# Sample states on SyncE's queue, with units paired across row groups and four cast buffers

**Profile.** How to read it: one execution, slowest core, us unless ns; L and a number is a source line. 1 busy time by engine, 2 the same in 40 slices (tenths; PEclk the granted TensorE clock), 3 DMA queues, 4 the chain that set the end, 5 groups by cost and what they waited for, 6 DMA issues and landing times.

```text
span 2137.0 us, 38712 instructions; the slowest of 8 cores (2124.5 to 2137.0 us)
## 1 busy us (share of the span) xinstructions
PE 1978.0 (93%) x12058; PEld 968.7 (45%) x12058; DVE 1160.1 (54%) x2947; ACT 770.4 (36%) x1480; POOL 206.3 (10%) x385
## 2 busy tenths in 40 slices
PE   4689799998999999979999899999999999997996
PEld 2334344444444444434444344444555555454554
DVE  3546354664356656447556657655354665656223
ACT  1334232432245435324334334443122545542111
POOL 0100011011111122111111111111000000000000
PEclk9899899999999999989999999999999999998998
DMA  8986799888775889888565765666453233332332
GB/s 185 209 211 156 191 225 228 216 195 232 211 219 174 218 199 232 189 225 257 193 201 205 214 220 187 211 223 195 156 130 127 81 104 100 109 117 87 114 116 97
DMA packets 128645, 382.37 MB, mean 179 GB/s; under 512 B 19872, under 2 KB 21920, under 8 KB 128416
## 3 DMA queue, kind: packets, MB, share of 16 engines
q1 hardware_dynamic: 86128, 255.09, 36.2%
q0 software_dynamic: 42320, 124.80, 27.5%
HBM read 334.88 MB, written 104.60 MB: 206 GB/s over the span
## 4 chain that ended last, share of the span: by engine, by line
PE 82%; DVE 7%; issue 4%; DMA 4%; ACT 2%; SPq 1%; DVEq 0%; POOL 0%; ACTq 0%; POOLq 0%
PE pb L842 38%; PE pb L1207 13%; PE pb L893 10%; PE pb L904 5%; DVE hT L1856 2%; PE pb L1235 2%; PE pb L1233 2%; PE pb L1047 1%; PE pb L1032 1%; PE pb L935 1%; PE pb L1172 1%; PE pb L947 1%; DMA xT<-xTp 1%; PE pb L1198 1%; PE pb L1036 1%
## 5 line engine op out<-in xcount | busy, mean ns | idle before, releaser
L842 PE MATMUL pb<-hT,wf 128*128 128x512 bf16 x2816 | 649.0, 380 | 1.2 <-DVE arF L1882 0.6
L842 PEld LDWEIGHTS pb<-hT,wf 128*128 128x128 bf16 x2816 | 266.8, 98 | 303.6 <-issue 14.9
L1207 PE MATMUL pb<-arF,wf 128*128 128x512 bf16 x1408 | 324.8, 381 | 6.8 <-DMA wf<-wt 6.8
L893 PE MATMUL pb<-wl,hT 128*128 128x512 bf16 x1024 | 241.2, 384 | 1.4 <-DVE arL L1563 0.8
L1207 PEld LDWEIGHTS pb<-arF,wf 128*128 128x128 bf16 x1408 | 132.9, 98 | 158.2 <-issue 14.6
L842 PE MATMUL pb<-hT,wl 128*128 128x512 bf16 x800 | 192.8, 389 | 8.1 <-DVE arL L1557 2.6
L1887 DVE TENSOR_TENSOR xT<-pb,xT 128x512 f32<-128x512 f32 x128 | 88.5, 691 | 168.8 <-PE pb L1207 168.3
L1451 ACT ACTIVATE sq<-xT 128x512 bf16<-128x512 f32 x152 | 90.0, 624 | 211.0 <-PE pb L1164 94.9
L893 PEld LDWEIGHTS pb<-wl,hT 128*128 128x128 bf16 x1024 | 97.9, 99 | 114.9 <-issue 11.9
L1376 ACT ACTIVATE arL<-pb,arL 128x256 bf16<-128x256 f32 (+1 forms) x256 | 98.5, 469 | 113.2 <-DVE arL L1714 108.4
L1921 DVE SCALAR_TENSOR_TENSOR arG<-arG,pb 128x512 f32<-128x512 f32 x128 | 87.8, 686 | 69.5 <-PE pb L1235 68.5
(11 more groups left out here) (197 smaller groups left out, 2405.9 us busy)
## 6 DMA issues: line engine op xcount, KB each, us to landing
wl<-wbd SPq DMA_DIRECT2D x123, 512.0 KB, 5.6
wf<-wbd SPq DMA_DIRECT2D x120, 512.0 KB, 4.2
wf<-wbd SPq DMA_DIRECT2D x96, 352.0 KB, 3.5
arG<-st_in POOLq DMA_DIRECT2D x128, 256.0 KB, 4.4
srs<-arG POOLq DMA_DIRECT2D x128, 256.0 KB, 4.2
wl<-wt POOLq DMA_DIRECT2D x41, 512.0 KB, 9.0
wbd<-wl SPq DMA_DIRECT2D x41, 512.0 KB, 10.0
wf<-wt POOLq DMA_DIRECT2D x40, 512.0 KB, 10.2
```

Of the source, the lines that this page charges most:

```text
L842: ins = e.matmul(bk[:, :n], unit[:, kc, cols], h[:, kc, :n], start=kc == 0, stop=kc == KC - 1)
L893: ins = e.matmul(bk[:, :], src[:, kc, c0:c0 + 128], unit[:, kc % 4, :], start=kc == 0, stop=kc == KC - 1)
L1207: ins = e.matmul(bk[:, :], unit[:, f, :], AFF["aT"][:, f, :], start=f == 0, stop=f == FH - 1)
```

**Timings so far.**

- median of three runs: 2139.48 us
- the profiled execution: its time, its span: 2138.01 us, 2137.0 us
- TensorE busy: 1978.0 us (93% of the span), 12058 matmuls
- VectorE, ScalarE, GpSimd busy: 1160.1, 770.4, 206.3 us
- share of the chain that ended last: TensorE 82%, VectorE 7%, issue 4%, DMA 4%
- state loads and stores, 128 each of 256 KB: landing 4.4 and 4.2 us after issue (medians)
- first and last state query matmul: 265.9 and 1488.3 us

**Task.**

```python
def step(s, qkv):                      # once for a sample sequence: chunk = 8
    qc, kc, vc = qkv
    scores = jnp.einsum('bihd,bjhd->bhij', qc, kc) * intra[None]
    o = jnp.einsum('bhij,bjhe->bihe', scores, vc)
    o = o + jnp.einsum('bihd,bhde->bihe', qc, s) * q_decay[None, :, :, None]
    s = s * chunk_decay[None, :, None, None] + jnp.einsum('bjhd,bjhe->bhde', kc * k_decay[None, :, :, None], vc)
    return s, o
...
ys, ss = retention_mixer(hs, pos_s, state_ret[r], xs.shape[1], *rw)   # ss is returned
```

**Patch.** The loads and stores of the states move from GpSimd's queue to SyncE's. The 16 sequences are taken in pairs b and b + 8, whose rows lie two groups of 32 rows apart, and TensorE does the query matmuls of both units of a pair one after the other, then the key matmul of each. Four cast buffers stand in place of two. The part of the constants that holds the sample mask (128 KB) leaves the second constant load and is loaded late, into the arena of layer 1. The order tables of all engines are replaced (left out here, but for the queue of GpSimd).

```diff
-        arG = sb("arG", [128, 9984], BF16)
+        arG = sb("arG", [128, 10880], BF16)
...
-        G1 = ... ("S0h", [2, 512], BF16) ...
+        G1 = ... ("S0h", [4, 512], BF16) ...
...
+        def state_unit(n):
+            j, a, w = n % (NB * 2) // 4, n // 2 % 2, n % 2
+            return n // (NB * 2), j + 8 * w, a
...
             for n in range(NU):                                   # pe_states
-                h, b, a = n // (NB * 2), n // 2 % NB, n % 2
-                g, r = b // 4, b % 4
-                rows = slice(32 * g, 32 * g + 32)
+                h, b, a = state_unit(n)
...
-                q.wait_ge(cas, n)
-                e.matmul(o[rows, :], G1["Qz"][:, a, r, rows], G1["S0h"][:, n % 2, :], start=False, stop=r == 3 and a == 1)
+                if n % 2 == 0:
+                    q.wait_ge(cas, n + 1)
+                    for m in (n, n + 1):
+                        _, b, a = state_unit(m)
+                        r, rows = b % 4, slice(b // 4 * 32, b // 4 * 32 + 32)
+                        e.matmul(o[rows, :], G1["Qz"][:, a, r, rows], G1["S0h"][:, m % 4, :], start=False, stop=r == 3 and a == 1)
+                    h, b, a = state_unit(n)
+                r, rows = b % 4, slice(b // 4 * 32, b // 4 * 32 + 32)
                 bk = bank_of(q, GR, ("pk", n), g_free)
                 e.matmul(bk[:, :], G1["KZ"][rows, r, a * 128:(a + 1) * 128], gq[rows, 512:1024], start=True, stop=True).then_inc(*g_full(("pk", n)))
...
                 q.wait_ge(s0d[n % NR], n)                         # act_states, cast(n)
-                if n >= 2:
-                    q.wait_ge(g_full, ("pk", n - 2))
+                if n >= 4:
+                    q.wait_ge(g_full, ("pk", n - 4))
...
-        def pool_states(q):
+        def state_transfers(q):
...
-                h, b, a = n // (NB * 2), n // 2 % NB, n % 2
+                h, b, a = state_unit(n)
...
-            e.dma_start(out=cb[:, 256:CB_N], in_=cb_d[:, 256:CB_N]).then_inc(*cb2d(0))
+            e.dma_start(out=cb[:, 256:CB_MSM], in_=cb_d[:, 256:CB_MSM]).then_inc(*cb2d(0))
...
+            e.dma_start(out=A1["msm"][:, :], in_=cb_d[:, CB_MSM:CB_N]).then_inc(*msd(0))
...
-            "pool": {"L": load_first(pool, "L"), "F": load_first(pool, "F"), "G": pool_states(pool), "X": pool_misc(pool)},
-            "sp": {"L": load_again(spq, "L"), "F": load_again(spq, "F"), "X": sp_misc(spq), "S": sp_sample(spq), "Y": sp_out(spq)},
+            "pool": {"L": load_first(pool, "L"), "F": load_first(pool, "F"), "X": pool_misc(pool)},
+            "sp": {"L": load_again(spq, "L"), "F": load_again(spq, "F"), "G": state_transfers(spq), "X": sp_misc(spq), "S": sp_sample(spq), "Y": sp_out(spq)},
...
     "pool": (
+        "X2 L9 F5 L23 F35 L9 F40 X3 "
```

More of the change, by code:

```diff
@@ L38 @@
     "pe": (
[22 rows of a table removed]
[22 rows of a table added]
     ),
     "act": (
[13 rows of a table removed]
[13 rows of a table added]
     ),
     "dve": (
[23 rows of a table removed]
[22 rows of a table added]
     ),
     "pool": (
-        "X2 L9 F5 L20 G3 L3 G5 F2 G1 F13 G1 F2 G2 F3 G1 F7 G1 F3 G1 F5 G3 L1 G1 L4 G3 L1 G2 L1 G2 L1 G2 L1 G33 F1 G1 F2 G2 F2 G4 F2 G2 F2 G2 F3 G2 F2 G2 F3 G2 "
-        "F2 G2 F3 G2 F2 G2 F3 G2 F2 G2 F3 G2 F2 G2 F3 G2 F2 G2 F1 G161 X2 "
+        "X2 L9 F5 L23 F35 L9 F40 X3 "
     ),
     "sp": (
[4 rows of a table removed]
[9 rows of a table added]
     ),
@@ L380, in build_program @@
         cf = sb("cf", [128, CF_N], F32)
-        cb = sb("cbt", [128, CB_N], BF16)
+        cb = sb("cbt", [128, CB_MSM], BF16)
         sp = sb("sp", [128, SP_N], F32)
@@ L425, in build_program @@
                           ("KcT", [NB, 128], BF16), ("qz", [NB * 2 * 8 * DS], BF16), ("oTs", [8, NS], BF16), ("kTs", [NS], BF16),
-                          ("vs", [128], BF16), ("ss", [4, 256], F32)])
+                          ("vs", [128], BF16), ("ss", [4, 256], F32), ("msm", [512], BF16)])
         XE = arL[:, UT_AT:UT_AT + 2 * KC * TT].bitcast(F32).rearrange("p (k t) -> p k t", k=KC)
@@ L434, in build_program @@
                           ("kTs", [2, NS], BF16)])
-        G1 = layout(arG, [("uTs", [16, NS], BF16), ("S0", [NR, 512], F32), ("S0h", [2, 512], BF16), ("Qz", [2, 4, NS], BF16),
+        G1 = layout(arG, [("uTs", [16, NS], BF16), ("S0", [NR, 512], F32), ("S0h", [4, 512], BF16), ("Qz", [2, 4, NS], BF16),
                           ("KZ", [4, 256], BF16), ("gq", [1664], BF16)])
@@ L703, in build_program @@
         s1d = [sig(f"st_S0{s}", [n for n in range(NU) if n % NR == s], 16) for s in range(NR)]
-        kcd, vcd = sig("ld_Kc", [0], 16), sig("ld_Vc", [0], 16)
+        kcd, vcd, msd = sig("ld_Kc", [0], 16), sig("ld_Vc", [0], 16), sig("ld_msm", [0], 16)
         outd = sig("st_out", ["ks0", "vs0"] + [("srp", h) for h in H4] + ["kp", "vp"] +
@@ L1101, in attention @@
                             q.wait_ge(kce, i // 2)
+                            q.wait_ge(msd, 0)
                             for u in range(2):
                                 stp = 248 - 8 * (i * 4 + half * 2 + u)
-                                msk = cb[:, CB_MSM:CB_MSM + 2 * stp].rearrange("p (a s) -> p a s", a=2)[:, :, 0:128]
+                                msk = A1["msm"][:, 0:2 * stp].rearrange("p (a s) -> p a s", a=2)[:, :, 0:128]
                                 e.matmul(bk[:, u * 256:u * 256 + 256].rearrange("p (a s) -> p a s", a=2), ident, msk, start=u == 0, stop=False)
@@ L1240, in pe_states @@
                     for i in range(4):
-                        ins = e.transpose(tb[:, i * 128:(i + 1) * 128], G1["S0h"][:, (n + 1) % 2, i * 128:(i + 1) * 128], ident)
+                        ins = e.transpose(tb[:, i * 128:(i + 1) * 128], G1["S0h"][:, (n + 1) % 4, i * 128:(i + 1) * 128], ident)
                     ins.then_inc(*g_full(("gt", h)))
@@ L1474, in cast @@
                 q.wait_ge(s0d[n % NR], n)
-                if n >= 2:
-                    q.wait_ge(g_full, ("pk", n - 2))
-                if n % 32 <= 1 and n >= 32:
+                if n >= 4:
+                    q.wait_ge(g_full, ("pk", n - 4))
+                if n % 32 <= 3 and n >= 32:
                     q.wait_ge(g_full, ("gt", n // 32 - 1))
-                e.activation(out=G1["S0h"][:, n % 2, :], in_=G1["S0"][:, n % NR, :], func=AF.Copy, bias=0.0, scale=1.0).then_inc(*cas(n))
+                e.activation(out=G1["S0h"][:, n % 4, :], in_=G1["S0"][:, n % NR, :], func=AF.Copy, bias=0.0, scale=1.0).then_inc(*cas(n))
             for n in range(NU):
@@ L1929, in dve_states @@
                     q.wait_ge(gon, h)
-                    e.tensor_tensor(out=G1["S0h"][:, (n + 1) % 2, :], in0=G1["S0"][:, n % NR, :], in1=gq[:, 1024:1536], op=ALU.mult).then_inc(*ggt(h))
+                    e.tensor_tensor(out=G1["S0h"][:, (n + 1) % 4, :], in0=G1["S0"][:, n % NR, :], in1=gq[:, 1024:1536], op=ALU.mult).then_inc(*ggt(h))
                     yield
@@ L2008, in pool_misc @@
             e.dma_start(out=A1["Kc"][:, :, :], in_=ck.rearrange("b k c -> k b c")).then_inc(*kcd(0))
+            yield
+            e.dma_start(out=A1["msm"][:, :], in_=cb_d[:, CB_MSM:CB_N]).then_inc(*msd(0))
             yield
```

**Outcome.** The edit cost 0.72% of the run time.

The changed kernel takes 2154.88 us (median of 16 runs) against 2139.57 us for the kernel before on the same chips: 1.0072 of it, with a 95% interval of 1.0050 to 1.0094.

What follows compares the result with a forecast made beforehand. TensorE was taken to bound the kernel, busy 1978.0 us of a span of 2137.0 us. Pairing 6.4 + 8, waits 4, less a price of 3, made about 15 us saved: 2124 us, between 2100 and 2145.

Steps and rivals of the forecast that it cites:

- The pairing term: TensorE's paired query matmuls: 6.4 us saved by fewer changes of shape, 8 of 13.8 us by running at once.
- the price: SyncE's queue: waits for state stores now stand ahead of weight reloads there; 3 us charged.
- The strongest way to the slower side: SyncE's queue: state stores hold back weight reloads; a tenth of 419.3 us reaching TensorE gives 2163 us.
- The waits term: TensorE's waits for the constant load (8.5 us) and first loads of weights (6.8 us): 4 of 15 us saved.

**Why the prediction was wrong.**

**The cause.** The changed kernel was forecast at 2124 us, from 2100 to 2145, and took 2154.9. The change made TensorE's work 17.9 us shorter and put 33.1 us of gaps and low clock into it. Two stretches of the new order tables (the tables that fix how each engine's work is interleaved) account for most: with two casts moved back behind feed-forward activations in ScalarE's order, and nothing else, the changed kernel took 2142.8 us instead of 2154.9; with the old tables in place behind the states alone, 2144.9 us; with both, 2132.8 us, which is 0.9968 of the kernel before. Neither stretch is about how TensorE works on a state.

**The pairing term was right in kind and too small.** It was put at 64 x 0.1 us for a change of shape saved, and 8 of a possible 13.8 us for two query matmuls at once. Together that is 14.4 us. The two run at once, 3 ns apart (median over all pairs); the work fell by 17.9 us with the change and by 19.0 us with the pairing alone in the kernel before, which took 2127.6 us against 2140.1. The Trainium skill, TensorEngine Tiling (Array Packing), section Tiling Modes, says that different tiles can run matmuls in parallel and that a change of tiling mode drains the engine. The trace agrees with the first, 3 ns from start to start for the two column groups; about 0.1 us beside the 0.216 us of columns at each change of shape fits the second, though no run shows that a drain is what takes it.

**The step that failed was the price.** The prediction charged 3 us, for weight reloads that might be held up behind state stores in SyncE's queue. Reloads did not matter: TensorE waited for them 1.0 us at most on any core. What it left out is that the order tables were new. They were put at nothing, without a reason, though they decide which instruction stands behind which wait; two stretches of them cost 22 us. In the first, four cast buffers let a cast (the copy of a state unit to bf16, on ScalarE) be placed early, and the cast of unit 4 was placed about 200 us ahead of its query, while its load was still on the way. ScalarE waited 12.2 us at it, the activation that would have freed TensorE's bank waited behind it, and TensorE stood 7.9 us and then worked at a granted clock of about 0.5. The Trainium skill, Perfetto Trace Analysis, section Per-engine timelines, calls ScalarE strictly first in, first out; the trace agrees: the cast that ScalarE waited for starts at 294.61 us and the activation behind it at 295.15 us. In the second, behind the states, TensorE's waits in a norm and in the first feed-forward matmuls are no longer covered by other work: 19.7 us of gaps on an average core there, 13.9 us with the old tables back.

**SyncE's queue was not the culprit under the new order.** The strongest way to the slower side was seen in stores that hold up weight reloads there. A store did hold the queue up (14.7 us, ahead of unit 4's load), but what came late was a state load and not a weight reload, and it reached TensorE only by the cast that was placed too early. With the states put back on GpSimd's queue and all else as changed, the kernel took 2170.1 us, 15 us more: TensorE then waited 18.2 instead of 3.2 us for casts. The move alone, under the old order, was not run.

**The waits term brought about 2 of its 4 us, and not for its reason.** 4 of 15 us were taken from a shorter constant load and from first loads of weights freed from GpSimd's queue. The wait for the constants went from 8.5 to 9.3 us on the slowest core though the load shrank by 128 KB. That for first loads of feed-forward weights went from 6.8 to 5.3 us there, and from 6.1 to 3.9 us as a mean of the eight cores; with the states back on GpSimd's queue it was 2.6 us, so the freed queue isn't what shortened it. The changed kernel was 5.2 us ahead of the kernel before after 107 us of work and had lost it again by 236 us; with the states back on GpSimd's queue it was 4.6 us ahead and with the pairing alone 0.7 us, so this lead too came with the new order.

**What stays open.** One thing is the 5 us between the change with both edits and the pairing alone: the work is the same and the gaps differ by 0.8 us, but 8.7 us more go to the lower clock (48.5 against 39.8 us), most of it among the states, and no run shows why the same sum of gaps cost more there. The other is the 6.5 us of gaps that came with the pairing alone, of which key matmuls that wait for their one bank are only 0.9 us (means of the eight cores).

**What to carry to other kernels.**

A new order of work is a change of its own and wants its own term: look at what stands behind each wait on an in-order engine, and above all at work placed early that waits for a transfer. A buffer more lets work start earlier; it doesn't make it ready, and work that is early without need blocks what is urgent behind it. When a bundle of changes comes out slower, split off the part that shortens the bottleneck's own work first: here it was worth 12.6 us alone.

**What the runs showed of the hardware.**

Two query matmuls of 512 columns whose outputs lie in different groups of 32 rows took 0.33 us together, the time of one. A gap of TensorE can cost more than its length: between before and after the gaps grew by 19.9 us and the time lost at the lower clock by 13.2 us. It need not: the pairing alone added 6.5 us of gaps and nothing at the lower clock (39.8 us in both), so these runs give no fixed price for a gap. And the waits of an engine that is not the bottleneck tell little by their sum: ScalarE waited 37.8 us for state loads in the kernel before, 121.8 us in the changed one and 148.7 us with the states back on GpSimd's queue, but also 79.2 us with the pairing alone, the fastest of all. What a wait costs is decided by what stands behind it.
